# Feed-forward layers as one program each, attention's lists reordered, and another order in a slot of the recurrence

### What is the reference?

```python
def rms_norm(x, g):
    return x * lax.rsqrt(jnp.mean(x * x, axis=-1, keepdims=True) + 1e-6) * g

def conv_ffn(x, w_up, conv_w, conv_b, w_down):      # causal depthwise convolution of width 3
    h = conv(x @ w_up, conv_w) + conv_b             # 1024 -> 5632 channels
    a, u = jnp.split(h, 2, axis=-1)
    return (jax.nn.gelu(a, approximate=True) * u) @ w_down   # 2816 -> 1024

def reference(x, ...):                              # x: 8 x 2048 x 1024, float32
    for l in range(2):
        h = rms_norm(x, norm_g[l, 0])
        if l == 0: h = rwkv7_time_mix(h, ...)       # 16 heads of 64, a state of 64 x 64 each
        else:      h = swa_sink_attention(h, k_sh, v_sh, ...)   # window 128, 16 query heads, 4 key heads
        x = x + rms_norm(h, norm_g[l, 1])
        h = conv_ffn(rms_norm(x, norm_g[l, 2]), w_up[l], conv_w[l], conv_b[l], w_down[l])
        x = x + rms_norm(h, norm_g[l, 3])
        if l == 0: k_sh, v_sh = shared_kv(x, kv_g, w_kv)
    return x
```

### Which lines change?

Each feed-forward layer becomes one block of the program. Its up matmuls use three pairs of PSUM banks in place of four, and the other two banks hold the norms' statistics. The sums of squares are taken tokens-on-partitions into 4 columns, GpSimd makes the power -0.5 of them, and TensorE spreads them again over a bank. The first 1024 tokens are normed ahead of the first half; the norm of the second half stands in the lists of the first half's down matmuls; the norm after the layer and the residual of the first half stand in the lists of the second half's up matmuls. Up and down weights are requested earlier, and the gate product's input is made in place. In the recurrence the same operations stand in another order on all four engines. In attention the large vector operations are cut in two and moved, with the output turned one step later.

```diff
@@ -699,9 +653,8 @@
         for u in SLOTS:
             if unit(u + 1): value(u + 1)
             if unit(u): level(u, 5)
+            if step(u - 1): step_y(u - 1, 2 * (u - 1) + 1)
             if unit(u + 1): value_tokens(u + 1)
-            if step(u - 1): step_s(u - 1, 2 * (u - 1) + 1)
-            if step(u - 1): step_y(u - 1, 2 * (u - 1) + 1)
             if unit(u): level(u, 6)
             if unit(u + 1): key_tokens(u + 1)
             if unit(u + 2): logits(u + 2)
@@ -710,8 +663,8 @@
             if step(u): step_w(u, 2 * (u))
             if unit(u + 1): matrices_k(u + 1)
             if step(u - 1): variance(u - 1, u + 2)
+            if step(u): step_u(u, 2 * (u))
             if unit(u + 2): receptance(u + 2)
-            if step(u): step_u(u, 2 * (u))
             if unit(u + 1): level(u + 1, 1)
             if step(u): step_s(u, 2 * (u))
             if step(u - 1): output_scale(u - 1)
@@ -719,13 +672,14 @@
             if unit(u + 2): key(u + 2)
             if step(u): step_y(u, 2 * (u))
             if unit(u + 1): level(u + 1, 3)
+            if step(u): step_w(u, 2 * (u) + 1)
             if unit(u + 2): key_norm(u + 2)
-            if step(u): step_w(u, 2 * (u) + 1)
+            if step(u): step_u(u, 2 * (u) + 1)
+            if unit(u + 2): key_scale(u + 2)
             if unit(u + 2): gate(u + 2)
-            if unit(u + 2): key_scale(u + 2)
-            if step(u): step_u(u, 2 * (u) + 1)
             if unit(u + 1): level(u + 1, 4)
             if unit(u + 2): bonus(u + 2)
+            if step(u): step_s(u, 2 * (u) + 1)
...
@@ -819,7 +773,6 @@
         for j in range(3):
             hidden(0, j)
         for u in SLOTS:
-            if unit(u - 1): value_tokens(u - 1)
             if unit(u - 1): key_tokens(u - 1)
             if unit(u): rates(u)
             if step(u - 3): output(u - 3)
@@ -831,13 +784,14 @@
             if unit(u - 1): powers(u - 1, 2)
             if unit(u): key_scaled(u)
             if unit(u): key_square(u)
+            if step(u - 2): step_w(u - 2, 2 * (u - 2) + 1)
             if unit(u - 1): powers(u - 1, 3)
-            if step(u - 2): step_w(u - 2, 2 * (u - 2) + 1)
             if step(u - 2): step_u(u - 2, 2 * (u - 2) + 1)
             if unit(u - 1): powers(u - 1, 4)
             if unit(u): gate(u)
             if unit(u): value(u)
             if unit(u - 1): powers(u - 1, 5)
+            if unit(u): value_tokens(u)
     def dve(e, w):
         def hidden(tg, j):
@@ -985,35 +939,35 @@
             for q in range(3):
                 mixed(0, kk, q)
         for u in SLOTS:
-            if spread(u + 1, 0): next_delta(u + 1, 0)
-            if unit(u + 1): rate_mult(u + 1)
-            if step(u - 1): step_s(u - 1, 2 * (u - 1))
-            if step(u - 1): step_b(u - 1, 2 * (u - 1))
+            if unit(u + 1): key(u + 1)
+            if unit(u + 1): receptance_key(u + 1)
+            if unit(u + 1): key_scale(u + 1)
             if spread(u + 1, 0): next_mixed(u + 1, 0, 0)
-            if unit(u + 1): key(u + 1)
-            if unit(u + 1): key_norm(u + 1)
-            if unit(u + 1): key_recip(u + 1)
-            if unit(u + 1): receptance_key(u + 1)
-            if unit(u + 1): receptance(u + 1)
-            if unit(u + 1): key_scale(u + 1)
-            if spread(u, 1): next_mixed(u, 1, 2)
             if spread(u + 1, 0): next_mixed(u + 1, 0, 1)
             if spread(u + 1, 0): next_mixed(u + 1, 0, 2)
             if unit(u + 1): bonus(u + 1)
             if unit(u + 1): bonus_gate(u + 1)
             if unit(u): factor(u)
             if spread(u + 1, 1): next_delta(u + 1, 1)
+            if spread(u + 1, 1): next_mixed(u + 1, 1, 0)
             if step(u - 1): step_s(u - 1, 2 * (u - 1) + 1)
             if step(u - 1): step_b(u - 1, 2 * (u - 1) + 1)
-            if spread(u + 1, 1): next_mixed(u + 1, 1, 0)
             if unit(u + 1): matrices_b(u + 1)
+            if spread(u + 2, 0): next_delta(u + 2, 0)
             if spread(u + 1, 1): next_mixed(u + 1, 1, 1)
+            if piece(u + 1) and (u + 1) % 8 > 5: hidden((u + 1) // 8 + 1, (u + 1) % 8 - 5)
             if unit(u + 1): matrices_bt(u + 1)
-            if piece(u + 1) and (u + 1) % 8 > 5: hidden((u + 1) // 8 + 1, (u + 1) % 8 - 5)
             if step(u - 1): variance(u - 1)
             if unit(u + 1): matrices_k(u + 1)
             if unit(u + 2): scan(u + 2)
             if step(u - 1): normalise(u - 1)
+            if step(u): step_s(u, 2 * (u))
+            if unit(u + 2): rate_mult(u + 2)
+            if step(u): step_b(u, 2 * (u))
+            if unit(u + 2): receptance(u + 2)
+            if spread(u + 1, 1): next_mixed(u + 1, 1, 2)
+            if unit(u + 2): key_norm(u + 2)
+            if unit(u + 2): key_recip(u + 2)
     def pool(e, w):
         def weights(v):
@@ -1097,19 +1051,19 @@
         e.memset(Sb[0], 0.0).then_inc(g_S0, 1)
         w.wait_ge(g_S0, 1)
         for u in SLOTS:
-            if unit(u): one(u)
-            if step(u - 2): step_s(u - 2, 2 * (u - 2) + 1)
             if step(u - 2): output(u - 2)
+            if step(u - 2): output_bonus(u - 2)
             if unit(u + 1): product_a(u + 1)
             if unit(u + 1): product_ka(u + 1)
             if unit(u + 1): product_kb(u + 1)
-            if step(u - 2): output_bonus(u - 2)
             if step(u - 1): step_s(u - 1, 2 * (u - 1))
             if unit(u + 3): weights(u + 3)
             if unit(u + 1): product_kt(u + 1)
+            if step(u - 1): step_s(u - 1, 2 * (u - 1) + 1)
             if unit(u + 2): rates(u + 2)
             if step(u - 1): variance(u - 1)
             if unit(u + 1): chunk_decay(u + 1)
+            if unit(u + 1): one(u + 1)
         w.wait_ge(g_z, NU + 3)
...
...
-def prenorm(k, gvec, tmp_off, inst):
...
-def ffn_up(k, l, hf, G, halo, wdn, cw, cb):
...
-def ffn_down(k, l, hf, G, wdn):
...
 def ffn(k, l):
...
+    k.wreset(OFF_H)
+    A = lambda n, dt: k.walloc(n, dt)
+    h = A(8 * 1024, BF16).rearrange("p (c t) -> p c t", c=8)
+    G = A(22 * 1024, BF16).rearrange("p (k t) -> p k t", k=22)
...
+    wdn = [A(22 * 128, BF16).rearrange("p (k f) -> p k f", k=22) for _ in range(2)]
+    NW, PF = 8, 6
+    wup = [A(8 * 128, BF16).rearrange("p (k f) -> p k f", k=8) for _ in range(NW)]
+    o = A(8 * 1024, F32).rearrange("p (c t) -> p c t", c=8)
...
+    OFF_C = k.wtop
+    cv = [A(1024, F32) for _ in range(4)]
+    k.wreset(OFF_C)
+    sq = [A(8 * 512, BF16).rearrange("p (c t) -> p c t", c=8) for _ in range(2)]
...
+    chan = lambda n: (n % 2) * 22 + n // 2
...
+    pair = lambda n: k.ps[:, (n % 3) * 1024:(n % 3 + 1) * 1024]
...
     def pe(e, w):
+        def up(hf, n):
+            N = base(hf) + n
             w.wait_ge(d_wup[N % NW], 16 * (N // NW + 1))
+            w.wait_ge(v_nm, NM0 + 8 * (norm(PRE[hf], 1) + 1))
+            if n < 3:
+                w.wait_ge(v_do, 2 * down(hf, 0))
+                w.wait_ge(v_cv, base(hf))
+            else:
+                w.wait_ge(v_cv, N - 2)
             for g in range(2):
                 for kk in range(8):
+                    ins = e.matmul(k.bank((n % 3) * 2 + g), wup[N % NW][:, kk, :], h[:, kk, gs[g]], start=kk == 0, stop=kk == 7)
             ins.then_inc(p_up, 1)
+        def down_block(hf, oc, g, lo=0, hi=22):
+            m = down(hf, oc)
+            q = 2 * m + g
+            w.wait_ge(d_wdn[m % 2], 16 * (m // 2 + 1))
+            if lo == 0:
+                w.wait_ge(v_cv, base(hf) + 42 + min(oc, 2))
+                if 2 * oc + g >= 6:
+                    w.wait_ge(v_do, q - 5)
+            for kk in range(lo, hi):
+                w.wait_ge(g_G, 22 * (2 * l + hf) + kk + 1)
+                ins = e.matmul(k.bank((2 * oc + g + 4) % 6), wdn[m % 2][:, kk, :], G[:, kk, gs[g]], start=kk == 0, stop=kk == 21)
+            if hi == 22:
+                ins.then_inc(p_dn, 1)
+
+        def stat(stage, g):
+            Q = norm(stage, g)
+            if stage < 2:
+                w.wait_ge(a_ns, 8 * (4 * l + 2 * stage + g + 1))
+            else:
+                w.wait_ge(a_os, 16 * (2 * l + stage - 2) + 15 + g)
+            w.wait_ge(v_ne, Q)
+            for tb in range(4):
+                for c in range(8):
+                    ins = e.matmul(k.bank(6, tb, tb + 1), sq[g][:, c, tb * 128:(tb + 1) * 128], k.onesb[:, 0:1], start=c == 0, stop=c == 7)
+            ins.then_inc(p_ns, 1)
+
+        def spread(stage, g):
+            Q = norm(stage, g)
+            w.wait_ge(g_np, Q + 1)
+            w.wait_ge(v_nm, NM0 + 8 * Q)
+            for tb in range(4):
+                ins = e.matmul(k.bank(7, tb * 128, (tb + 1) * 128), rs[:, g, tb:tb + 1].to_broadcast([128, 128]), k.ident, start=True, stop=True)
+            ins.then_inc(p_nb, 1)
+
+        stat(0, 0)
+        stat(0, 1)
+        spread(0, 0)
+        spread(0, 1)
+        for hf in range(2):
+            for n in range(44):
+                up(hf, n)
+                if hf == 1 and n == 0: stat(2, 1)
+                if hf == 1 and n == 2: spread(2, 0)
```

(267 more changed lines are left out.)

150 lines of the change are left out of this document (12 added, 138 removed).

### What did one profiled run look like?

How to read it: one execution, slowest core, us unless ns; L and a number is a source line. 1 busy time by engine, 2 the same in 40 slices (tenths; PEclk the granted TensorE clock), 3 DMA queues, 4 the chain that set the end, 5 groups by cost and what they waited for, 6 DMA issues and landing times. The chain is left out here.

```text
span 2886.8 us, 66779 instructions; the slowest of 8 cores (2862.6 to 2886.8 us)
## 1 busy us (share of the span) xinstructions
PE 2181.0 (76%) x26240; PEld 1166.2 (40%) x26240; DVE 1615.5 (56%) x2267; ACT 1188.1 (41%) x1936; POOL 1085.4 (38%) x1053
## 2 busy tenths in 40 slices
PE   2378888888888364697949792889987399749974
PEld 0155655556555221243424341445544144314432
DVE  5355666666554166775178615456654577147825
ACT  2155665666555122343124311466654344104510
POOL 0345666666665233243054304011121144144413
PEclk7699999999999577798979896789977599879987
DMA  5321222221121240353324335111000144334432
GB/s 173 53 39 36 56 42 42 56 42 35 36 42 22 57 154 0 48 77 57 61 43 78 61 61 67 30 31 16 16 15 1 25 67 70 61 86 76 77 60 79
DMA packets 84532, 154.97 MB, mean 54 GB/s; under 512 B 33760, under 2 KB 35040, under 8 KB 82688
## 3 DMA queue, kind: packets, MB, share of 16 engines
q0 software_dynamic: 52480, 109.86, 23.3%
q1 hardware_dynamic: 31744, 40.84, 4.3%
HBM read 244.77 MB, written 15.73 MB: 90 GB/s over the span
## 5 line engine op out<-in xcount | busy, mean ns | idle before, releaser
L1227 PE MATMUL pp<-arena 128*128 128x512 bf16 x2816 | 618.6, 382 | 127.0 <-DMA arena<-w_up 127.0
L1227 PEld LDWEIGHTS pp<-arena 128*128 128x128 bf16 x2816 | 275.1, 98 | 470.1 <-issue 140.6
L1305 PE MATMUL pp<-arena 128*128 128x512 bf16 x1408 | 318.4, 387 | 62.1 <-PEq L97 62.1
L1214 POOL TENSOR_TENSOR arena<-arena 128x1024 bf16<-128x1024 f32 x88 | 207.4, 2357 | 360.5 <-DVE arena L1260 180.5
L1239 ACT ACTIVATE arena<-pp,par_sb 128x1024 f32<-128x1024 f32 x176 | 211.9, 1204 | 288.8 <-PE pp L1227 284.2
L1249 DVE SCALAR_TENSOR_TENSOR arena<-pp,par_sb,arena 128x1023 f32<-128x1023 f32 x176 | 225.6, 1282 | 126.7 <-ACT arena L1239 117.5
L1251 DVE SCALAR_TENSOR_TENSOR arena<-pp,par_sb,arena 128x1022 f32<-128x1022 f32 x176 | 225.5, 1281 | 18.4
L1305 PEld LDWEIGHTS pp<-arena 128*128 128x128 bf16 x1408 | 139.9, 100 | 236.8 <-issue 77.2
L798 ACT ACTIVATE arena<-pp 128x1536 bf16<-128x1536 f32 (+1 forms) x160 | 204.8, 1280 | 69.0 <-PE pp L622 56.3
L1328 DVE COPY arena<-pp 128x512 f32<-128x512 f32 x64 | 44.3, 692 | 328.2 <-PE pp L1305 328.2
L488 PE MATMUL pp<-arena 128*128 128x512 bf16 x768 | 201.1, 407 | 31.2 <-DVE arena L860 20.9
(11 more groups left out here) (225 smaller groups left out, 4704.6 us busy)
## 6 DMA issues: line engine op xcount, KB each, us to landing
arena<-w_up POOLq DMA_DIRECT2D x176, 256.0 KB, 4.5
arena<-w_rkv POOLq DMA_DIRECT2D x32, 768.0 KB, 7.2
arena<-w_down POOLq DMA_DIRECT2D x32, 704.0 KB, 6.3
arena<-x SPq DMA_DIRECT2D x8, 2048.0 KB, 22.5
arena<-w_q POOLq DMA_DIRECT2D x32, 256.0 KB, 4.4
y<-arena SPq DMA_DIRECT2D x32, 256.0 KB, 2.1
arena<-zs SPq DMA_DIRECT2D x4, 1024.0 KB, 25.4
hs<-arena SPq DMA_DIRECT2D x3, 1026.0 KB, 5.8
```

What stands on the lines that cost most here:

```text
L1214: e.tensor_tensor(G[:, i, :], ga[i % 2], cv[n % 4], ALU.mult).then_inc(g_G, 1)
L1227: ins = e.matmul(k.bank((n % 4) * 2 + g), wup[N % NW][:, kk, :], hT[:, kk, 1 + tg * 512: 1 + (tg + 1) * 512], start=kk == 0, stop=kk == 7)
L1305: ins = e.matmul(k.bank((oc % 2) * 2 + g), wdn[oc % 2][:, kk, :], G[:, kk, g * 512:(g + 1) * 512], start=kk == 0, stop=kk == 21)
```

### How long did it take before?

| | |
|---|---|
| time, median of 3 runs (lowest to highest) | 2942.86 us (2895.64 to 3053.51) |
| the profiled execution's own time | 2888.31 us |
| its span on the slowest core (all cores 2862.6 to 2886.8) | 2886.8 us |
| TensorE busy, matmul and weight load | 2181.0 us (76%), 1166.2 us |
| VectorE, ScalarE, GpSimd busy | 1615.5, 1188.1, 1085.4 us |
| granted clock of TensorE, mean of each core | 0.865 to 0.870 of full speed |

### What did the forecast say?

TensorE was taken to set the feed-forward pace, with the loss between blocks. Savings of 227 us there, 15 in recurrence and 10 in attention made 252 off 2888: about 2640 us; predicted 2650, range 2600 to 2715.

### Faster or slower?

New time over old: 0.9309, so faster.

The four executions of the changed kernel took 2693.01, 2693.65, 2815.11 and 2928.33 us, median 2754.38 us; before, the median of four is 2919.25 us (2890.57 to 3053.51). In the two longer ones the cores of one die ran at a granted clock of 0.78 to 0.84, the others at 0.88 to 0.89, as in some executions of the kernel before too; all that follows compares executions without that. The ratio to the kernel before is 0.9309, with a 95% interval of 0.9269 to 0.935. The span averaged over the cores went from 2876.9 to 2677.0 us: 200 us less.

What follows compares the result with a forecast made beforehand.

Steps and rivals of the forecast that it cites:

- Norm and residual between the halves: Feed-forward layers: the first half's norm and residual move under the second half's up matmuls; 41 us saved twice, 82 us.
- Up to down: Feed-forward layers: down matmuls start before the last gate products, taking most of four gaps of 14 us or more; 45 us.
- Norm ahead: Before each feed-forward layer: norm shrinks to 1024 tokens without 3.3 us reciprocals, 28 of 66 us remain; 38 us twice, 76.
- Layer ends: Each feed-forward layer's end: 16 residuals at 1.6 us stay on GpSimd, scalings overlap them; 12 us saved twice, 24 us.
- Recurrence: Recurrence: a shorter chain of state steps gives part of the 118 us in which TensorE is not busy; 15 us.
- Attention: Attention: TensorE's waits on VectorE's maxima shrink when large operations are cut; 10 us saved.
- The rival: Recurrence: state loop closes later, costing 8 us in each of 32 slots, 256 us; about 2950 us; slower by over 2%: 0.02.

### Why was the prediction right or wrong?

The main cause of the outcome is that the two feed-forward layers, which TensorE paces, no longer stop it between their stages. With that program alone, in the kernel before, the ratio was 0.9321 (0.9281 to 0.9361), the same as 0.9309 (0.9269 to 0.935) for the whole change. The two layers lost 98 and 102 us, together the 200 us by which the mean span fell.

**The predicted time was wrong.** It was 2650 us, 2600 to 2715, and the measured median is 2754.38 us. The step that put the median outside the range is the starting point: the forecast subtracted from one profiled execution of 2888 us, which is below all three measured times (2895.64 to 3053.51, median 2942.86), and its range left no room for the spread between executions. Two of the four executions after took 2815.11 and 2928.33 us. The other two took 2693 us, which is inside the range, but 43 us above the forecast and 53 above its sum of about 2640 us. So the saving of 252 us was too high by 52, and the terms below say where.

**Norm and residual between the halves, 41 us twice, 82 us forecast: right in size.** The gaps went from 85.6 to 1.8 us. Moved back between the halves, with every operation unchanged, the same work made gaps of 24.7 us and 52 us in all. So hiding, the way that was forecast, is the larger part, some 24 us of each gap; the other 17 to 19 us came with cheaper operations and one end of a block less.

**Up to down, 45 us forecast: too small, and for a wrong reason.** The forecast put the gap down to the last gate products and supposed that an early start of the down matmuls wins it back. It took all the idle time between blocks as spent on VectorE, GpSimd and ScalarE, though in the 14 us that it read VectorE and ScalarE had done nothing and GpSimd 1.36 us. The four gaps of 62.1 us vanished. With the down matmuls held until all products were done they were 6.8 to 7.3 us: that is the products' part. In the other 8 us of each the first down weights, requested only after the last product, landed (6.3 us in the mean), and the block of the program ended, with GpSimd's DRAIN up to 1.9 us behind that landing. The change moves the request forward and drops the block's end together; which of them gave how much is read from the trace of before and not tested. The wait for the next norm's squares in the first halves was foreseen at 7 us and makes the down stage of the first half 10.7 us longer than that of the second (87.1 and 76.4 us). Against before, the first halves' stages grew by 11.3 us together and the second halves' shrank by 9.5, so up to down gave 62 us net.

**Norm ahead, 38 us twice, 76 us forecast: too large by 32 us.** What was left was estimated well (28 us; from the block's start to the first up matmul it took 26.1 and 26.3 us). What was there was not: the 66 us window, from 1132 to 1198 us, began 9 us before the norm's block, inside the output projection, and ended 9 us after the first up matmul. From the block's own start to the first up matmul it was 47.9 and 48.3 us, so 44 us went in all.

**Layer ends, 24 us forecast: 8.6 us came.** The forecast counted GpSimd's 16 additions and their overlap with the scalings, and both are in the trace (19.6 us, beside VectorE's 10.7). It missed that GpSimd is now the last engine to end, and that its DRAIN, 8.55 us after the last addition, is no longer hidden: before, VectorE ended last. With half of the last additions given to VectorE, GpSimd ended first, the DRAIN began beside VectorE's work, and the ends fell from 33.9 and 33.4 to 24.4 and 25.3 us.

**Recurrence, 15 us forecast: wrong.** The step taken was that an earlier state step shortens the time, since TensorE was busy for only 667 of 785 us. With the new order alone the ratio to before was 1.001 (0.9996 to 1.0025): nothing, or a few us lost. In the traces the order exchanges waits: TensorE's waits on VectorE fall from 60.2 to 41.1 us in the mean of the cores, and those on ScalarE rise from 25.5 to 53.2 us, above all on its copies of the powers and of W, where fewer other matmuls stand between a step and what it needs. That these copies cancel the gain was argued from the waits; no run changes them one by one. Of the 8 us by which the block is longer in the profile of the whole change (897.3 against 889.1), part can be scatter: with the old order in another execution it took 894.4 us. But all six profiles with the new order are longer than both with the old one (895.9 to 900.1 us), so a small loss is likely.

**Attention, 10 us forecast: 6.9 us,** from 478.0 to 471.1 us in the traces, against 478.0 us with attention left as before beside the new feed-forward program. That part was not run alone.

**The rival, a recurrence of 8 us more in each slot, did not come.** The block moved by 8 us in all. Nor does the rival's time of 2950 us follow from its terms: 2888 us, less the 237 us of the other parts and plus 256, are about 2907.

After subtraction: of the 252 us foreseen from the profile, 32 were missing in the norm ahead, 15 at the layers' ends, 23 in the recurrence, 3 in attention, and 17 more came from up to down and 2 from the halves and as much from the up stages, which leaves 200.

### What carries over to other kernels?

Where one engine paces a stage, look at its idle stretches between the stages: joining blocks of the program, requesting the next stage's weights early and putting the work between the stages under the next matmuls gained 7% here, and reordering lists inside a stage that is already overlapped gained nothing measurable. At the end of a block, ask which engine ends last; if it is the one that requests the DMAs, its closing DRAIN is in the open, so let it end first. Measure a gap from the stage's own first instruction, not from a window that reaches into the stage before.
